# Samples' keys scored beside the prompt's attention, their values beside the output projection, and the feed-forward in one pass

**Profile.** How to read it: one execution, slowest core, us unless ns; L and a number is a source line. 1 busy time by engine, 2 the same in 40 slices (tenths; PEclk the granted TensorE clock), 3 DMA queues, 4 the chain that set the end, 5 groups by cost and what they waited for, 6 DMA issues and landing times.

```text
span 2645.4 us, 28423 instructions; the slowest of 8 cores (2627.8 to 2645.4 us)
## 1 busy us (share of the span) xinstructions
PE 1688.4 (64%) x9552; PEld 982.2 (37%) x9552; DVE 951.9 (36%) x2224; ACT 661.7 (25%) x1436; POOL 390.5 (15%) x663
## 2 busy tenths in 40 slices
PE   1787647787555555555663964344477999478984
PEld 1343212334444444454232453333343444234442
DVE  3212345552555555523224085322213121421213
ACT  3211356753333333310014352000002101221012
POOL 1000010000111111100111000000012728035240
PEclk9999768997555556655786975555577999789997
DMA  7200021000000000024564003222223849137261
GB/s 169 54 0 1 1 41 17 1 1 6 1 1 1 1 1 1 1 67 117 131 128 72 1 1 128 95 96 95 96 32 48 101 47 113 66 42 91 25 76 65
DMA packets 133309, 134.25 MB, mean 51 GB/s; under 512 B 22158, under 2 KB 115982, under 8 KB 133135
## 3 DMA queue, kind: packets, MB, share of 16 engines
q0 software_dynamic: 87552, 51.44, 15.8%
q1 hardware_dynamic: 45615, 81.01, 9.4%
HBM read 168.57 MB, written 16.37 MB: 70 GB/s over the span
## 4 chain that ended last, share of the span: by engine, by line
PE 48%; DVE 17%; ACT 10%; issue 10%; DMA 10%; POOL 3%; SPq 1%; DVEq 0%; ACTq 0%; POOLq 0%
PE ps L350 20%; PE ps L2093 6%; PE ps L573 5%; PE ps L1943 4%; DMA Kt_as<-cmk 3%; PE ps L351 3%; PE ps L1162 2%; ACT Y_d L1171 2%; DVE prod_as L1889 2%; DMA xin_b<-x_p 1%; DVE nxn_m L413 1%; PE ps L1045 1%; DMA ndel_s<-Sn_ds 1%; ACT sfl_q L819 1%; ACT sfl_q L815 1%
## 5 line engine op out<-in xcount | busy, mean ns | idle before, releaser
L1943 PE MATMUL ps<-pS_as,Vt_as 128*128 128x1 f32 x512 | 111.3, 352 | 163.1 <-ACT pS_as L1951 163.1
L350 PE MATMUL ps<-hT_f,wg_f 128*128 128x512 bf16 (+1 forms) x770 | 158.4, 343 | 32.0 <-DVE aT_f L2141 26.3
L1943 PEld LDWEIGHTS ps<-pS_as,Vt_as 128*128 128x128 f32 x512 | 110.4, 332 | 164.1 <-issue 164.1
L2141 DVE TENSOR_TENSOR aT_f<-ps,sgf_f 128x512 bf16<-128x512 f32 (+1 forms) x110 | 62.6, 586 | 295.3 <-ACT sgf_f L2110 295.3
L2093 PE MATMUL ps<-wdn_f,aT_f 128*128 128x512 bf16 (+1 forms) x748 | 162.7, 379 | 6.6 <-DVE aT_f L2141 6.6
L438 PE MATMUL ps<-idb_m,nxn_m 128*128 128x128 bf16 (+1 forms) x424 | 51.7, 298 | 171.4 <-DVE nrs_m L408 82.2
L355 POOL DMA_DIRECT2D wg_f<-w_gate x192 | 102.5, 606 | 365.0 <-PE ps L351 294.8
L350 PE MATMUL ps<-hT_f,wu_f 128*128 128x512 bf16 (+1 forms) x770 | 156.0, 339 | 0.0
L350 PE MATMUL ps<-hT_m,wsl_m 128*128 128x512 bf16 (+2 forms) x742 | 155.2, 350 | 0.0
L2110 ACT ACTIVATE sgf_f<-ps 128x512 f32<-128x512 f32 (+1 forms) x110 | 54.2, 513 | 370.1 <-PE ps L351 370.1
L573 PE MATMUL ps<-upad_bu,diag_b 128*128 128x512 bf16 x496 | 117.1, 401 | 26.5 <-DVE diag_b L686 26.5
(11 more groups left out here) (339 smaller groups left out, 3194.2 us busy)
## 6 DMA issues: line engine op xcount, KB each, us to landing
Vt_as<-cmv SPq DMA_DIRECT2D x32, 512.0 KB, 4.4
Kt_as<-cmk SPq DMA_DIRECT2D x32, 512.0 KB, 6.1
wdn_f<-w_down POOLq DMA_DIRECT2D x88, 128.0 KB, 5.9
wg_f<-w_gate POOLq DMA_DIRECT2D x160, 64.0 KB, 2.9
wu_f<-w_up POOLq DMA_DIRECT2D x160, 64.0 KB, 3.3
xin_b<-x_p SPq DMA_DIRECT2D x16, 512.0 KB, 4.4
S_ds<-sdel SPq DMA_DIRECT2D x32, 256.0 KB, 3.1
xr_o<-x_p SPq DMA_DIRECT2D x16, 512.0 KB, 3.4
```

The costliest lines, as they stand in the source:

```text
L350: pe.e.matmul(out, lhsT=lhs(kc), rhs=rhs(kc), start=(kc == 0), stop=False)
L1943: ins = pe.e.matmul(ps[7][:, c:c + 1], lhsT=Vt[s % 3][:, mt, c * 128:(c + 1) * 128], rhs=pS[:, mt, h:h + 1], start=(mt == 0), stop=(mt == 1))
L2141: dve.e.tensor_tensor(out=aT[:, gi * 2 + cc, t0:t0 + n], in0=ps[(q % 2) * 2 + 1][:, 0:n], in1=sgf[q % 2][:, 0:n], op=ALU.mult).then_inc(*u ...
```

**Old kernel.**

- median of 3 runs: 2648.82 us (2647.37 to 2650.32)
- the profiled execution: span on its slowest core (core 2): 2645.4 us
- spans of the 8 cores: 2627.8 to 2645.4 us
- busy on core 2: PE 1688.4, DVE 951.9, ACT 661.7, POOL 390.5 us
- stages before the prompt's attention: 0 to 1522 us
- prompt's attention: 1522 to 1610 us
- samples' attention: 1610 to 1932 us
- output projection: 1932 to 2010 us
- feed-forward: 2010 to 2645 us

**Task.**

```python
def memory_attend(h, mem_k, mem_v, w_mq, w_mo):
    q = (h @ w_mq).reshape(bsz, seq, MEM_HEADS, MEM_HD)          # 4 heads of 256
    s = jnp.einsum('blhd,bmhd->bhlm', q, mem_k) * (MEM_HD ** -0.5)
    pr = jax.nn.softmax(s, axis=-1)
    o = jnp.einsum('bhlm,bmhd->blhd', pr, mem_v)
    return o.reshape(bsz, seq, MEM_HEADS * MEM_HD) @ w_mo        # 1024 x 1024

def swiglu(h, w_gate, w_up, w_down):                             # 1024 x 2816, twice, and back
    return (jax.nn.silu(h @ w_gate) * (h @ w_up)) @ w_down

x = x + memory_attend(rms_norm(x, norm_mem_q), mem_k, mem_v, w_mq, w_mo)
x = x + swiglu(rms_norm(x, norm_ffn), w_gate, w_up, w_down)
y = rms_norm(x, norm_f)
```

**Patch.**

- In the prompt's attention, each step also scores one sample. The query of the samples is transposed first, stored to a DRAM tensor `q_d` in bf16, and loaded again broadcast over 128 partitions, one sample at a time, into three buffers `qb`. VectorE multiplies a key tile with it and sums in one instruction per head, 8 a sample, into `scS`. SP loads keys into four buffers. The weights of the output projection are loaded here too, and the gains of the next norm.
- The softmax of all 16 samples and 4 heads is done once, on 64 partitions, beside the first tile of the output projection. The probabilities go into `Pz`, a zeroed tensor in which each sample has one nonzero column of 16.
- The output projection takes 21 steps. A step has one tile's projection, the norm's transposes of the tile three steps back, and one sample's values: the values are now the moving operand, 256 columns, and the four heads write to partitions 0, 32, 64 and 96 of one bank, which accumulates over the samples. The samples' own tile comes last. The feed-forward's norm thus runs inside this stage, into `hT` for all 17 tiles.
- The feed-forward makes one pass over all 2064 tokens: 2 x 11 chunks in blocks of 416, 416, 416, 416 and 400 tokens over three pairs of banks, with gate and up released separately; 12 weight groups, one DMA for each tensor; down for all 17 tiles after each half of the chunks; the final norm of tile t-1 beside the down of tile t.
- Two barriers become one, since the samples' attention is no stage any more.

The helpers `norm_square`, `norm_root`, `norm_mean`, `norm_scale`, `norm_evict_act`, `norm_evict_dve` and `norm_transpose` hold the old norm's instructions, one each. Removed lines are left out below.

```diff
     pbf = [B.t([128, 1024], BF16, "pbf%d" % i) for i in range(2)]
     ptb = [B.t([128, 8, 128], BF16, "ptb%d" % i) for i in range(2)]
+    Kt = [B.t([128, 1024], F32, "Kt%d" % i) for i in range(4)]
+    wmo1 = B.t([128, 8, 512], BF16, "wmo1")
+    scS = B.t([128, 2, 64], F32, "scS")
+    qtok = Alloc(nc, off_junk, off_nxn, "qt").t([16, 1024], BF16, "qtok")
+    Bq = Alloc(nc, off_nxn, off_hT, "qb")
...
+    Vt = [B.t([128, 2, 1024], F32, "Vt%d" % i) for i in range(6)]
+    Pz = B.t([128, 8, 256], F32, "Pz")
+    sme = B.t([64, 256], F32, "sme")
+    smr = B.t([64, 8], F32, "smr")
+    osb = B.t([128, 256], F32, "osb")
+    hT3 = hT
...
+    B = Alloc(nc, mXe, None, "f4")
+    aT = B.t([128, 11, TT], BF16, "aT")
...
+    sgf = [B.t([128, 416], F32, "sgf%d" % i) for i in range(3)]
+    fs = [B.t([128, 8], F32, "fs%d" % i) for i in range(2)]
+    gF = gam
...
+            if 0 <= step - 1 < NS:
+                dve_score(dve, step - 1)
+
+
+    def sp_keys(sp):
+        sp.e.dma_start(out=gam[:], in_=pr_d[:, PR_GFFN:PR_GFFN + 1024]).then_inc(*up16("gam", 3))
         for s in range(NS):
...
             for mt in range(2):
                 k = s * 2 + mt
...
+                if k >= 4:
+                    sp.wait_ge(*on("dve_as", "sc", k - 4))
+                sp.e.dma_start(out=Kt[k % 4][:, :],
+                               in_=cmk[s].rearrange("(p m) c -> p m c", m=2)[:, mt, :]).then_inc(
+                    *up16("Kt%d" % (k % 4), k))
+            if s == 0:
+                sp.wait_ge(*on("act_as", "qt"))
+                sp.e.dma_start(out=q_d[:, :], in_=qtok[:, :]).then_inc(*up16("qtd"))
+                sp.wait_ge(*on("qtd"))
+            if s >= 3:
+                sp.wait_ge(*on("dve_as", "sc", s * 2 - 5))
+            sp.e.dma_start(out=qb[s % 3][:, :],
+                           in_=q_d[s:s + 1, :].to_broadcast([128, 1024])).then_inc(*up16("qb%d" % (s % 3), s))
+
+    def pe_qtok(pe):
+        pe.wait_ge(*on("dve_at", "qs"))
+        for c in range(8):
+            ins = pe.e.transpose(out=psb[7][0:NS, c * 128:(c + 1) * 128], in_=qs_s[:, c, :], identity=idb[:])
+        ins.then_inc(*up("pe_as", "qt"))
+
+    def act_qtok(act):
+        act.wait_ge(*on("pe_as", "qt"))
+        act.e.activation(out=qtok[:], in_=psb[7][0:NS, 0:1024], func=AF.Copy).then_inc(*up("act_as", "qt"))
...
+    def dve_score(dve, s):
+        dve.wait_ge(*on("qb%d" % (s % 3), s))
         for mt in range(2):
             k = s * 2 + mt
...
+            dve.wait_ge(*on("Kt%d" % (k % 4), k))
+            for h in range(4):
+                hs = slice(h * 256, (h + 1) * 256)
+                ins = dve.e.scalar_tensor_tensor(out=Kt[k % 4][:, hs], in0=Kt[k % 4][:, hs], scalar=1.0,
+                                                 in1=qb[s % 3][:, hs], op0=ALU.mult, op1=ALU.mult,
+                                                 accum_out=scS[:, mt, s * 4 + h:s * 4 + h + 1])
+            ins.then_inc(*up("dve_as", "sc", k))
+
+
+    def sp_values(sp):
+        for s in range(NS):
+            if s >= 6:
+                sp.wait_ge(*on("pe_as", "o", s - 6))
+            sp.e.dma_start(out=Vt[s % 6][:, :, :],
+                           in_=cmv[s].rearrange("(p m) c -> p m c", m=2)).then_inc(*up16("Vt%d" % (s % 6), s))
...
+    def dve_probs1(dve):
+        dve.e.memset(osb[:], 0.0).then_inc(*up("dve_as", "oz"))
...
+    def act_probs(act):
+        act.wait_ge(*on("dve_as", "nm"))
+        act.e.activation(out=sme[:], in_=ps[7][0:64, 0:256], func=AF.Exp, bias=smr[:, 1:2],
+                         accum_out=smr[:, 2:3]).then_inc(*up("act_as", "ex"))
...
+    def dve_probs3(dve):
+        dve.wait_ge(*on("pe_as", "pT"))
+        dve.wait_ge(*on("pool_as", "pz"))
+        for mt in range(2):
+            ins = dve.e.tensor_copy(out=Pz[:, mt * 4:(mt + 1) * 4, 0:256:17],
+                                    in_=ps[7][:, 256 + mt * 64:256 + (mt + 1) * 64].rearrange(
+                                        "p (s h) -> p h s", h=4))
+        ins.then_inc(*up("dve_as", "Pz"))
+
+    def pool_probs(pool):
+        pool.e.memset(Pz[:], 0.0).then_inc(*up("pool_as", "pz"))
+
+    def pe_value(pe, s):
+        if s == 0:
+            pe.wait_ge(*on("dve_as", "Pz"))
+        pe.wait_ge(*on("Vt%d" % (s % 6), s))
+        for mt in range(2):
+            for h in range(4):
+                ins = pe.e.matmul(ps[6][32 * h:32 * h + 16, 0:256], lhsT=Pz[:, mt * 4 + h, s * 16:(s + 1) * 16],
+                                  rhs=Vt[s % 6][:, mt, h * 256:(h + 1) * 256], start=(s == 0 and mt == 0),
+                                  stop=(s == NS - 1 and mt == 1))
         ins.then_inc(*up("pe_as", "o", s))
 
...
+    def act_values(act):
+        act.wait_ge(*on("pe_as", "o", NS - 1))
+        act.wait_ge(*on("dve_as", "oz"))
+        for h in range(4):
+            ins = act.e.activation(out=osb[32 * h:32 * h + 16, :], in_=ps[6][32 * h:32 * h + 16, 0:256],
+                                   func=AF.Copy)
+        ins.then_inc(*up("act_as", "o"))
...
+    def pe_values_t(pe):
...
+    def dve_values(dve):
...
+    MOS = NT + 5
+
+    def mo_at(step):
+        return step if 0 <= step < NT else NT if step == NT + 1 else None
+
+    def pool_wmo(pool):
+        pool.e.dma_start(out=wmo[1][:, :, :], in_=w_mo[:, 512:1024].rearrange("(k p) c -> p k c", p=128)).then_inc(
+            *up16("wmo", 1))
+        pool.e.dma_start(out=wmo[0][:, :, :], in_=w_mo[:, 0:512].rearrange("(k p) c -> p k c", p=128)).then_inc(
+            *up16("wmo", 0))
+
+    def pe_mo(pe):
+        pe_probs(pe)
+        pe.wait_ge(*on("wmo", 0))
+        for step in range(MOS):
+            t = mo_at(step)
+            if t is not None:
+                n, c0 = rows(t), t * 128
+                if t >= 2:
+                    pe.wait_ge(*on("dve_mo", "x1", t - 2))
+                if t == NT:
+                    pe_values_t(pe)
+                    pe.wait_ge(*on("dve_as", "ao"))
+                for half in range(2):
+                    mm8(pe, ps[2 + (t % 2) * 2 + half][:n, :], lambda kc: aoT[:, kc, c0:c0 + n],
+                        lambda kc: wmo[half][:, kc, :]).then_inc(*up("pe_mo", "mm", t, half))
+            if step == 0:
+                pe_probs2(pe)
+            t = mo_at(step - 3)
+            if t is not None:
+                norm_transpose(pe, J3 + t, rows(t))
...
+                pe_value(pe, step - 1)
+
+    def act_mo(act):
+        act_probs(act)
+        for step in range(MOS):
+            t = mo_at(step)
+            if t == NT:
+                act_values(act)
+            if t is not None:
+                act.wait_ge(*on("dve_mo", "x1", t))
+                norm_square(act, J3 + t, x1[:rows(t), t, :], rows(t))
...
+            if step == 0:
+                dve_probs3(dve)
+            t = mo_at(step - 1)
+            if t is not None:
+                norm_mean(dve, J3 + t, rows(t))
+            t = mo_at(step - 2)
+            if t is not None:
+                if t == 0:
+                    dve.wait_ge(*on("gam", 3))
+                norm_scale(dve, J3 + t, x1[:rows(t), t, :], rows(t))
+            t = mo_at(step - 3)
+            if t is not None and (J3 + t) % 2 == 1:
+                norm_evict_dve(dve, J3 + t, rows(t), t * 128, hT3)
...
+    FB = [(i * 416, 416) for i in range(4)] + [(1664, 400)]
+    NF = 110
+
+    def fq(q):
+        f, bi = (q % 55) // 5, q % 5
+        return q // 55, f, FB[bi][0], FB[bi][1]
...
+    def pe_gate_up(pe, q):
+        fh, f, t0, n = fq(q)
+        g, cc = fgroup(q)
+        pe.wait_ge(*on("gu%d" % (g % 2), g))
+        if q >= 3:
+            pe.wait_ge(*on("dve_f", "a", q - 3))
+        b = 2 * (q % 3)
+        mm8(pe, ps[b][:, 0:n], lambda kc: wg[g % 2][:, kc, cc * 128:(cc + 1) * 128],
+            lambda kc: hT3[:, kc, t0:t0 + n]).then_inc(*up("pe_f", "g", q))
+        mm8(pe, ps[b + 1][:, 0:n], lambda kc: wu[g % 2][:, kc, cc * 128:(cc + 1) * 128],
+            lambda kc: hT3[:, kc, t0:t0 + n]).then_inc(*up("pe_f", "u", q))
+
...
+    def dve_up(dve, q):
+        fh, f, t0, n = fq(q)
+        if q >= 55:
+            dve.wait_ge(*on("pe_f", "dn", 0, NT, 1))
+        dve.wait_ge(*on("act_f", "sg", q))
+        dve.wait_ge(*on("pe_f", "u", q))
+        dve.e.tensor_tensor(out=aT[:, f, t0:t0 + n], in0=ps[2 * (q % 3) + 1][:, 0:n], in1=sgf[q % 3][:, 0:n],
+                            op=ALU.mult).then_inc(*up("dve_f", "a", q))
+
+    def pe_down(pe, fh, t):
+        n = rows(t)
+        for half in range(2):
+            if (fh, t) != (0, 0):
+                pe.wait_ge(*on("dve_f", "x", *((fh, t - 1, half) if t else (0, NT, half))))
+            for k in range(11):
+                ins = pe.e.matmul(ps[6 + half][:n, :], lhsT=aT[:, k, t * 128:t * 128 + n],
+                                  rhs=wdn[half][:, k, :], start=(k == 0), stop=(k == 10))
+            ins.then_inc(*up("pe_f", "dn", fh, t, half))
...
+    def pool_ffn(pool):
+        for g in range(12):
+            fh, gi = g // 6, g % 6
```

(49 more changed lines are left out.)

525 lines of the change are left out of this document (164 added, 361 removed).

**Estimate beforehand.** The samples' attention was taken as bound by latency, the feed-forward by TensorE. Terms: 1521.9 unchanged + 153.0 attention with scores + 106.8 projection with values + 493.3 feed-forward = 2275.0 span, plus 3.4: 2278 us, range 2228 to 2333.

**After the run.** Change in run time: -14.8%.

The changed kernel takes 2258.14 and 2253.04 us; two more runs of it, 2317.39 and 2402.56, were disturbed by a lower granted clock on one or both dies and are left out. Against the kernel before on the same chip the ratio is 0.8517, 95% interval [0.8499, 0.8535], so about 2256 us where 2648.8 stood: 393 us less. The forecast was 2278, 371 less, range 2228 to 2333. The profiled execution took 2258.14 us, of which the slowest core's span is 2256.5, where the sum of the prediction had 2275.0. The forecast puts 3.4 us on top of the span; that figure sets the median of several runs against the span of one, and within one run it is 1.6 here.

A forecast was written before the change was run, and what follows sets the result against it.

The forecast's parts named there:

- The samples' ring: Old samples' attention: matmuls, key loads, scoring and softmax wait on each other, 20.7 us a sample, 322 us in all.
- rival B: Value matmuls all overlap and the score read-out is nearly free: about 2240 us, chance 0.12.
- the tail: End of the output projection's stage, from the last sample's values through the samples' tile: 13.1 us that nothing hides.
- Score price: VectorE in the prompt's attention: 0.396 us issue plus 0.10 read-out a score, 8 a sample, 63.5 us for 16 samples.
- Values, 1.9 us a sample: Value matmuls beside the output projection: sixteen records, half overlapped, 1.7 us plus 0.2 for switching.
- The first weights: Feed-forward start: TensorE waits in the open for the first gate and up weights, 11.8 us.
- The short block: Old 16-column block in gate and up: with two bank pairs TensorE waits for VectorE, 1.85 us more a chunk.
- The cover for the keys: Prompt's attention: each step hides a sample's keys and broadcast query, 1.25 MB in some 9 us, 140 GB/s.
- A (2302): Value matmuls don't overlap: 3.4 us a sample in place of 1.9, +24 us, chance 0.18.
- C (2312): Scores run at half rate as three streams share a port: 6.1 us a sample, +34 us, chance 0.09.
- D (2303): The values' transfers become the bound: 1 MB takes 7.8 us, about +25 us, chance 0.05.
- E (2747): The longer feed-forward is granted only 1.2 GHz: gate, up and down add 469 us, chance 0.01.

The follow-up runs named there:

- experiment 4: Changed kernel with the accumulator left out of the score instructions, so the sums are missing: span 2256.5 us, ratio 0.8534 to the kernel before.
- experiment 3: Changed kernel with the score instruction's scalar 1.0 read from memory instead of a constant: span 2263.4 us, ratio 0.8570 to the kernel before.
- experiment 2: Changed kernel with the value matmuls reordered, heads outside and key tiles inside: span 2255.9 us, ratio 0.8570 to the kernel before.
- experiment 1: Changed kernel with all value matmuls in one column group instead of four: span 2294.3 us, ratio 0.8684 to the kernel before.
- experiment 8: Changed kernel with the first two gate and up weight tensors issued after the seventh sample's values: span 2245.3 us, ratio 0.8495 to the kernel before.
- Experiment 7: Changed kernel with all 16 samples scored behind the prompt's last attention step: span 2291.2 us, ratio 0.8664 to the kernel before.
- experiment 5: Changed kernel with the query in f32, two buffers instead of three, next norm's gains loaded later: span 2257.3 us, ratio 0.8542 to the kernel before.
- experiment 6: Changed kernel with each sample scored two attention steps later: span 2248.6 us, ratio 0.8503 to the kernel before.

**Why the prediction was right, and where its sizes were off.**

**The sign, the place and the main sizes held.** The samples' ring was latency, and it is gone; the feed-forward came out at 494.9 for 493.3, with 13.97 us a chunk and 4.75 a tile as written. The forecast, 2278, is 1% above what came, inside the range. But the case that came is rival B (all groups overlap, read-out nearly free, about 2240), which had 0.12. That 2278 is so near is luck in part: the attention with its scores and the mixed stage up to its tail were priced 35.9 us too high (19.2 + 3.2 + 0.7 + 12.8), and the wait for the query, the tail, the profiled core's start and the feed-forward came 17.4 us too low (8.2 + 4.0 + 3.6 + 1.6).

**Score price, 0.496 a piece, measured 0.346: 19.2 us too much.** Two parts. The read-out was priced at 0.10 from a row of ScalarE; VectorE's is hidden (experiment 4), 12.8 us. And the row for the fixed part reads its scalar from memory (experiment 3), 0.05 us in the forecast, 6.4 us in 128. The other way went 8.2 us of wait for the first query, for which the sum had no term: it priced the copy of the query (1.3 us) but not its way to memory and back. What is left, 3.2, is put down to the thin end of the stage. Together 19.2 - 8.2 + 3.2 = 14.2. The prediction had named a period of 7.2 as the sign of a wrong price; it came at 7.79.

**Values, 1.9 us a sample, measured 0.99: 13.7 us too much in 15 samples.** The reason given, that only queue neighbours overlap, is false (experiment 2); all four groups run at once (experiment 1), near the bound of 0.85. With 0.9 us more for the transposes and the remainder, the steps are 12.8 us under the forecast, the start 0.7 under and the tail 4.0 over: 9.5. On the drain at a change of tiling that the Trainium skill states (TensorEngine Tiling, Key Properties): 0.99 - 0.85 leaves 0.14 us a step for it at most, if the groups overlap in full. The Trainium skill (TensorE: Matmul & The Clock Gate, Part 3) has a factor of 2.38 for three column tiles; four gave 3.6 here.

The tail took 17.1 us for 13.1. The samples' matmuls came behind a gap and took 5.2 us, not 3.5; TensorE waited 1.0 us for the norm; and on ScalarE the root of the samples' tile stood behind the eviction of an earlier tile, from 1757.4 to 1758.3, a wait of one engine's queue for another's, which the prediction had named as a way to be wrong. The granted clock from 1748 to 1756 was 0.79, a mean of the two levels of 1.2 and 2.4 GHz, where it had been 1.00 up to the gap.

**Feed-forward: right sum, two terms off against each other.** The first weights: issue 1.8 for 8.5, landing 9.6 for 3.3. The prediction had named a late landing of one large DMA as a way to be wrong; it came, and that the quick issue made up for it is luck. An earlier start takes the wait away (experiment 8). Whether the landing would be sooner without the next 2 MB, issued right behind, was not tried. The short block: 0.41 us, but this term was never in the forecast, only in the reason; there the third pair and the even blocks do the same work twice. The end behind TensorE's last matmul took 8.1 us for 6.5.

**The cover for the keys** was named and not priced. Experiment 7 prices it at 35 us, more than any term in dispute.

**Rivals that fell.** A (2302): experiment 1 is a kernel with rival A's condition, 2294 of span. C (2312): the pitch of 0.346, and experiment 5 for an f32 query. D (2303): no value waits for its transfer at 4.99 us a step. E (2747): the granted clock is 0.98 to 1.00 in gate, up and down.

**What stays open.** No run takes the feed-forward's norm out of the mixed stage again, nor the pass back into two halves; what these two bring is read from the stages of the two profiles, not from a run of their own.

**What to carry to other kernels.**

Where two engines both idle, look for the ring between them, and then price the merged step by the engine that fills up, form by form: a price put together from a row with a scalar in memory and another engine's read-out was over 40% high here. Put small matmuls with few output rows into different column groups; of the two orders tried, neither was better. Ask of each merge what it really hides: here it was the keys' transfer, not VectorE's work; and look at the first turn of a new loop, where a round trip through memory or the first weights stand in the open.

**What the runs showed that was not expected.**

- Four column groups with 16 output rows each, f32, 16 records: 0.99 us; in one group 3.56 us; the order of the queue makes no difference (1.01).
- VectorE's scalar_tensor_tensor, 128x256 in SBUF: a pitch of 0.346 us with a constant, 0.405 with a scalar in memory; an accumulator adds nothing to it, a second f32 source neither. The Trainium skill (Perfetto Trace Analysis, Optimizing Scalar/DVE Operations) has some 60 ns of access overhead an instruction on SBUF; at the forecast's 1.04 ns an element it is 0.346 - 0.267 = 0.08 us here.
- A store of 32 KB to memory and the wait for it: 7.5 us beside the loads of that moment, and 7.8 more for the broadcast back. Two steps of the prompt hide it (experiment 6).
- One DMA of 1 MB from POOL issues in 0.88 us where eight took 4.23; the wait for the first two was 12.3 us all the same. No run here has eight in that place.
